# One streaming encoder layer: VectorE's side work in the seven-product down stage in halves, its weight differences on GpSimd

**Trace summary.** The page is one execution under the profiler, slowest core; times in us unless marked ns, Lnnn a source line. Parts: engine busy times, 40 slices in busy tenths (PEclk is TensorE's granted clock), DMA queues, the critical chain, the costliest instruction groups (busy, mean ns, idle before and its releaser), DMA issues.

```text
span 1576.7 us, 22978 instructions
## 1 busy us (share of the span) xinstructions
PE 1480.3 (94%) x7764; PEld 1230.8 (78%) x7764; DVE 1005.4 (64%) x1881; ACT 753.8 (48%) x1547; POOL 671.3 (43%) x553
## 2 busy tenths in 40 slices
PE   7998999999998999999999999999969999999975
PEld 6985787787777789978878888888857787777754
DVE  5377677778866544334586565566577777677766
ACT  5466676777676776533443434334333323322311
POOL 3301465656612441023555554465443534434434
PEclk9998999999999999999999999999979999999987
DMA  7310312112055521043223344333643234343244
GB/s 225 86 28 16 103 49 52 37 50 65 21 104 130 148 77 53 28 147 120 94 100 125 130 157 157 112 137 144 229 186 128 88 132 148 133 142 126 79 154 147
DMA packets 123884, 172.97 MB, mean 110 GB/s; under 512 B 46424, under 2 KB 95992, under 8 KB 121592
## 3 DMA queue, kind: packets, MB, share of 16 engines
q1 hardware_dynamic: 119696, 137.99, 28.2%
q10 hardware_dynamic: 4072, 33.51, 5.2%
HBM read 119.59 MB, written 51.88 MB: 109 GB/s over the span
## 4 chain that ended last, share of the span: by engine, by line
PE 57%; DVE 7%; issue 3%; ACT 3%; SPq 1%; POOL 1%; DMA 0%; DVEq 0%; ACTq 0%; POOLq 0%
PE wide L389 9%; PE wide L391 9%; PE wide L390 9%; PE paired L389 7%; PE paired L391 6%; PE paired L390 6%; PE paired L1984 4%; PE wide L1957 2%; PE paired L1968 2%; DVE t_sum L2929 2%; DVE aT_lo L2915 1%; DVE wu_lo L2915 1%; ACT aT_hi L2909 1%; DVE acc L3010 1%; DVE acc L3038 0%
## 5 line engine op out<-in xcount | busy, mean ns | idle before, releaser
L2168 POOL TENSOR_TENSOR wu_lo<-raw_u,wu_hi 128x512 fp32r<-128x512 f32 x64 | 87.5, 1387 | 158.4 <-ACT wu_hi L2163 158.4
L389 PE MATMUL paired<-w_hi,aT_hi 128*128 128x512 f32 x320 | 132.1, 413 | 1.4 <-PEq L424 1.4
L391 PE MATMUL paired<-w_hi,aT_lo 128*128 128x512 f32 x320 | 126.4, 395 | 0.0
L390 PE MATMUL paired<-w_lo,aT_hi 128*128 128x512 f32 x320 | 126.0, 394 | 0.0
L3010 DVE TENSOR_TENSOR acc<-wide,acc 128x512 f32<-128x512 f32 x116 | 79.7, 687 | 48.9 <-PE wide L391 48.9
L374 POOL TENSOR_TENSOR w_lo<-stage,w_hi 128x512 fp32r<-128x512 f32 (+1 forms) x50 | 64.4, 1305 | 99.2 <-ACT w_hi L369 99.2
L1070 ACT ACTIVATE spare<-scores,sl_key 128x768 bf16<-128x768 f32 (+2 forms) x96 | 100.1, 1042 | 11.4 <-DVE sl_key L1176 3.8
L2977 POOL TENSOR_TENSOR aT_lo<-t_sum,aT_hi 128x1024 fp32r<-128x1024 f32 x24 | 64.9, 2711 | 95.1 <-ACT aT_hi L2891 95.1
L389 PE MATMUL paired<-aT_hi,wu_hi 128*128 128x512 f32 x232 | 93.6, 403 | 11.0 <-DVE acc L3010 8.4
L2168 POOL TENSOR_TENSOR wu_lo<-w_sum,wu_hi 128x512 fp32r<-128x512 f32 x60 | 96.8, 1644 | 0.0
L390 PE MATMUL paired<-aT_lo,wu_hi 128*128 128x512 f32 x232 | 92.1, 397 | 0.0
(11 more groups left out here) (388 smaller groups left out, 4546.9 us busy)
## 6 DMA issues: line engine op xcount, KB each, us to landing
f_scratch<-f_out ACTq DMA_DIRECT2D x16, 1984.0 KB, 6.1
w_all<-f_scratch SPq DMA_DIRECT2D x32, 896.0 KB, 4.8
raw_u<-in_w_up SPq DMA_DIRECT2D x16, 1024.0 KB, 5.3
raw_d<-in_w_down SPq DMA_DIRECT2D x16, 1024.0 KB, 7.3
stage<-in_w_in SPq DMA_DIRECT2D x32, 256.0 KB, 3.3
stage<-mix_scratch SPq DMA_DIRECT2D x9, 512.0 KB, 4.0
h_scratch<-ob_h SPq DMA_DIRECT2D x9, 512.0 KB, 2.9
fn_h<-h_scratch SPq DMA_DIRECT2D x9, 512.0 KB, 4.9
```

The costliest lines, as they stand in the source:

```text
L389: nc.tensor.matmul(out, lhs[0], rhs[0], start=first, stop=False, skip_group_check=onto)
L390: nc.tensor.matmul(out, lhs[0], rhs[1], start=False, stop=False, skip_group_check=onto)
L391: return nc.tensor.matmul(out, lhs[1], rhs[0], start=False, stop=last, skip_group_check=onto)
L2168: self.nc.gpsimd.tensor_tensor(self.room.wu[1][:, s], self.source(i), self.room.wu[0][:, s].bitcast(F32), ALU.subtract).then_inc(self.lo_d ...
```

**Starting point.**

| | before |
|---|---|
| median of 3 runs | 1574.82 us (1574.28 to 1575.14) |
| the profiled execution's own time; its span | 1578.45 us; 1576.7 us |
| PE busy, of the span | 1480.3 us (94%) |
| DVE; ACT; POOL busy | 1005.4 us (64%); 753.8 us (48%); 671.3 us (43%) |
| down layer, `lo` of weight differences on POOL (L2977, 128x1024) | 24 of 2711 ns mean |
| weight differences on DVE (L2929, 128x1024) | 16 of 1278 and 14 of 1219 ns mean |
| `lo` of rows on DVE (L2915, 128x1792) | 16 of 2580 and 15 of 2358 ns mean |
| sums of banks on DVE (L3010, 128x512) | 116 of 687 and 60 of 683 ns mean |

**Reference program.**

```python
mix = jnp.concatenate([o_ret.astype(x.dtype), o_att.astype(x.dtype)], axis=-1) @ w_out
h = x + rms_norm(mix, g_post_mix)
f = rms_norm(h, g_pre_ffn) @ w_up               # 1152 tokens x 1024 -> 4096
f = jnp.square(jax.nn.relu(f)) @ w_down         # 4096 -> 1024
y = h + rms_norm(f, g_post_ffn)
```

**Patch.**

- Most differences of weight blocks (`weight_sum`) go from VectorE to GpSimd; those of the first step stay on VectorE. Each is done in two halves.
- The `lo` part of a unit's rows (`rows_lo`) is made in two halves, behind the second and the fourth bank sum of the unit before. Before, it stood as one instruction ahead of that unit's sums.
- In the last step the two normalizations stand behind the fifth and the sixth bank sum, not ahead of the sums.
- The seven products, the odd tile's two halves and the splits are in another order. `T1`, `T2` and `T4` now have one buffer and `B22` has two; each difference has a raw buffer of its own.
- The raw weights of a step are loaded up to two steps ahead. The last store of `f` is issued by SyncE, not by ScalarE.
- At the passage from the up to the down layer, two differences stand ahead of the `c22` block, and the first `rows_lo` behind it.

The changed buffer places, the signal counts that follow from the new order and the layout of `wd` are left out here.

```diff
...
-        self.t_sum = [at(f"t_sum{i}", o, [P, 2, 512]) for i, o in enumerate((16384, 20480, 40960))]
+        self.t_sum = [at(f"t_sum{i}", o, [P, 2, 512]) for i, o in enumerate((16384, 20480, 40960, 45056))]
...
     def sync(sp):
-        pass
+        store(sp, STEPS - 1)
...
-                room.down_lo(dve)
+                room.down_sums(dve, ("T3", "T1"))
             dve.wait_ge(used, products_before(n) + 6)
             dve.wait_ge(keep_done, keep5(n + 1))
             cells = block(n, A22C)
             nc.vector.tensor_tensor(cells, tiles(first[n % 2]), tiles(kept[1]), ALU.add).then_inc(formed, 1)
             square("c22", cells, x22(n + 1))
...
-                room.down_sums(dve)
+                room.down_lo(dve)
+                room.down_sums(dve, ("T2", "T4"))
             sums(n)
...
-SPLIT_ORDER = ("B11", "B21", "T1", "T3", "T2", "T4", "B22")
-PRODUCTS = (("B11", A11C, "a"), ("T1", S1C, "b"), ("B21", A12C, "c"), ("T3", S3C, "d"), ("T2", S2C, "a"), ("B22", S4C, "b"),
-            ("T4", A22C, "d"))
-SUMS = ("T1", "T3", "T2", "T4")
+FIRST_SPLITS = ("B11", "B21", "T3", "T1", "T2", "T4", "B22")
+SPLIT_ORDER = ("B11", "B21", "B22", "T3", "T1", "T2", "T4")
+PRODUCTS = (("B11", A11C, "a"), ("T3", S3C, "d"), ("B21", A12C, "c"), ("T1", S1C, "b"), ("T2", S2C, "a"), ("T4", A22C, "d"),
+            ("B22", S4C, "b"))
+SUMS = ("T3", "T1", "T2", "T4")
...
-                sp.wait_ge(d_lo, COMB * d)
+                sp.wait_ge(d_lo, split_at(d - 1, "B22"))
+                sp.wait_ge(t_done, sum_at(d - 1, "T4"))
...
-            if d < LAST_STEP:
-                weights_in(sp, d + 1)
+            if d == 0:
+                weights_in(sp, 1)
             rows_in(sp, d, 3)
             if d < LAST_STEP:
                 rows_in(sp, d + 1, 0)
                 rows_in(sp, d + 1, 1)
+                if d + 2 <= LAST_STEP:
+                    weights_in(sp, d + 2)
                 odd_rows_in(sp, d + 1)
...
-    def rows_lo(dve, u):
+    def rows_lo(dve, u, n):
         d, k = units[u]
         dve.wait_ge(f_hi, u + 1)
         out, raw = (room.fT_odd, raw_odd[:]) if k == ODD_TILE else (fT[pair(d, k) % 2], raw_f[pair(d, k) % 2])
-        nc.vector.tensor_tensor(out[1], raw, out[0].bitcast(F32), ALU.subtract).then_inc(f_lo, 1)
-
-    def weight_sum(dve, d, w):
-        dve.wait_ge(d_in, 32 * (d + 1))
-        if w == "T4":
-            dve.wait_ge(d_lo, split_at(d, "T1"))
-        elif d >= 1:
-            dve.wait_ge(d_lo, split_at(d - 1, {"T1": "T4"}.get(w, w)))
+        op = nc.vector.tensor_tensor(out[1][:, n], raw[:, n], out[0][:, n].bitcast(F32), ALU.subtract)
+        if n == 1:
+            op.then_inc(f_lo, 1)
+
+    def weight_sum(eng, d, w, n):
+        eng.wait_ge(d_in, 32 * (d + 1))
+        if d >= 1:
+            eng.wait_ge(d_lo, split_at(d - 1, w))
+            eng.wait_ge(t_done, T_DONE + len(SUMS) * d)
         else:
-            dve.wait_ge(used, OVER + 5)
+            eng.wait_ge(used, OVER + 5)
         if w in ("T2", "T4"):
-            dve.wait_ge(t_done, sum_at(d, {"T2": "T1", "T4": "T2"}[w]))
+            eng.wait_ge(t_done, sum_at(d, {"T2": "T1", "T4": "T2"}[w]))
         x, y = {"T1": (source["B12"], source["B11"]), "T3": (source["B12"], source["B22"]),
                 "T2": (source["B22"], t_sum["T1"][:]), "T4": (source["B21"], t_sum["T2"][:])}[w]
-        nc.vector.tensor_tensor(t_sum[w][:], x, y, ALU.subtract).then_inc(t_done, 1)
+        return eng.tensor_tensor(t_sum[w][:, n], x[:, n], y[:, n], ALU.subtract)
...
-        rows_lo(dve, 0)
-        weight_sum(dve, 0, "T1")
-
-    def down_sums(dve):
-        for w in ("T3", "T2"):
-            weight_sum(dve, 0, w)
+        rows_lo(dve, 0, 0)
+        rows_lo(dve, 0, 1)
+
+    def down_sums(dve, names):
+        for w in names:
+            weight_sum(dve, 0, w, 0)
+            weight_sum(dve, 0, w, 1).then_inc(t_done, 1)
...
-                for w in {1: ("B11", "B21"), 2: ("T1", "T3"), 3: ("T2", "T4"), ODD_TILE: ("B22",)}.get(k, ()):
+                for w in {1: ("B11", "B21", "B22"), 2: ("T3",), 3: ("T1", "T2", "T4")}.get(k, ()):
                     weights_hi(act, d + 1, w)
...
-        for d in range(LAST_STEP + 1):
-            for w in SPLIT_ORDER:
-                pool.wait_ge(d_hi, split_at(d, w))
-                s = slot(d, w)
-                nc.gpsimd.tensor_tensor(s[1], source[w] if w in source else t_sum[w][:], s[0].bitcast(F32),
-                                        ALU.subtract).then_inc(d_lo, 1)
+        def split(d, w):
+            pool.wait_ge(d_hi, split_at(d, w))
+            s, x = slot(d, w), source[w] if w in source else t_sum[w][:]
+            for n in range(2):
+                op = nc.gpsimd.tensor_tensor(s[1][:, n], x[:, n], s[0][:, n].bitcast(F32), ALU.subtract)
+            op.then_inc(d_lo, 1)
+
+        def sums(d, names):
+            for w in names:
+                weight_sum(pool, d, w, 0)
+                weight_sum(pool, d, w, 1).then_inc(t_done, 1)
+
+        for w in FIRST_SPLITS:
+            split(0, w)
+        for d in range(1, LAST_STEP + 1):
+            sums(d, ("T3", "T1"))
+            for w in ("B11", "B21", "B22"):
+                split(d, w)
+            sums(d, ("T2", "T4"))
+            for w in ("T3", "T1", "T2", "T4"):
+                split(d, w)
...
-            add(c11, b["a"], u, 0, zero)
-            add(c22, b["b"], u, 1, zero)
-            add(c11, b["c"], u, 2, False)
-            add(c22, b["d"], u, 3, False)
-            add(acc_u[k], b["a"], u, 4, zero)
-            add(c12, b["b"], u, 5, zero)
-            add(c21, b["d"], u, 6, zero)
+            for i, (cells, name, opens) in enumerate(((c11, "a", zero), (c22, "d", zero), (c11, "c", False), (c22, "b", False),
+                                                      (acc_u[k], "a", zero), (c21, "d", zero), (c12, "b", zero))):
+                add(cells, b[name], u, i, opens)
+                between(i)
...
-        weight_sum(dve, 0, "T4")
+        def beside(u, d, k):
+            def between(i):
+                if i in (1, 3):
+                    rows_lo(dve, u + 1, i // 2)
+                if i in (4, 5) and d == LAST_STEP and k >= 1:
+                    normalize(2 * k - 6 + i)
+            return between
+
         for u, (d, k) in enumerate(units):
-            if u + 1 < len(units):
-                rows_lo(dve, u + 1)
-            if d == LAST_STEP and 1 <= k < ODD_TILE:
-                normalize(2 * k - 2)
-                normalize(2 * k - 1)
             if k != ODD_TILE:
-                add_pair(u, d, k)
+                add_pair(u, d, k, beside(u, d, k))
                 if d == LAST_STEP:
                     spread(u, k)
             else:
+                if u + 1 < len(units):
+                    rows_lo(dve, u + 1, 0)
+                    rows_lo(dve, u + 1, 1)
                 add_odd(u, d, 0)
                 add_odd(u, d, 1)
-            if d < LAST_STEP:
-                for w in {1: ("T1", "T3"), 2: ("T2",), 3: ("T4",)}.get(k, ()):
-                    weight_sum(dve, d + 1, w)
...
-                for m, (x, y) in enumerate(((("B11", 0), ("B21", 1)), (("B22", 2), ("T3", 0)))):
+                for m, (x, y) in enumerate(((("B22", 2), ("T3", 0)), (("B11", 0), ("B21", 1)))):
...
```

More of the change, by code:

```diff
@@ L2085, in __init__ @@
         piece = lambda v, k: [u[:, 1024 * k:1024 * (k + 1)].rearrange("p (n c) -> p n c", n=2) for u in v]
-        self.wd = {"B11": (piece(xb, 0), piece(flat, 5)), "T1": (piece(xb, 1), piece(flat, 6)),
-                   "T3": (piece(xb, 2), piece(flat, 7)), "B21": (piece(xb, 3), [v[:] for v in late]),
-                   "T2": (piece(flat, 2),), "B22": (piece(flat, 3),), "T4": (piece(flat, 4),)}
+        self.wd = {"B11": (piece(xb, 0), piece(flat, 5)), "T3": (piece(xb, 1), piece(flat, 6)),
+                   "B21": (piece(xb, 2), piece(flat, 7)), "B22": (piece(xb, 3), [v[:] for v in late]),
+                   "T1": (piece(flat, 2),), "T2": (piece(flat, 3),), "T4": (piece(flat, 4),)}
         rows = lambda v, first, j: [u[:, first:first + 2 * j * P].rearrange("p (n c) -> p n c", n=2) for u in v]
-        self.fT = [rows(flat, 0, 7), rows(wu, 2 * KH * P, 7)]
+        self.fT = [rows(flat, 0, 7), rows(wu, PAIR, 7)]
         self.fT_odd = rows(wu, 8 * KH * P, 3)
@@ L2093, in __init__ @@
         w_all = at("w_all", 106496, [P, 2, SLOTS * KH * P])
-        self.raw_f = [w_all[:, :, KH * P * s:KH * P * s + 7 * P] for s in (0, 6)]
+        self.raw_f = [w_all[:, :, i:i + PAIR] for i in (0, 8 * KH * P - PAIR)]
         self.raw_odd = at("raw_odd", 147456, [P, 2, 3 * P])
-        self.t_sum = [at(f"t_sum{i}", o, [P, 2, 512]) for i, o in enumerate((16384, 20480, 40960))]
+        self.t_sum = [at(f"t_sum{i}", o, [P, 2, 512]) for i, o in enumerate((16384, 20480, 40960, 45056))]
         acc = [at(f"acc{i}", o, [P, D]) for i, o in enumerate(
@@ L2099, in __init__ @@
         self.acc = [v[:] for v in acc] + [stage[:, 1]]
-        extra = at("acc_extra", 45056, [P, D])
```

(43 more changed lines are left out.)

**Outcome.** Change in run time: -2.3%.

The changed kernel takes 1538.20 us (median of 4 runs, 1537.74 to 1539.62), against 1574.98 us before. The ratio is 0.9766, with a 95% interval from 0.9749 to 0.9783, so the change saves 36.8 us. The profiled execution took 1538.04 us, with a span of 1536.2 us.

What follows compares the result with a forecast made beforehand. PE was taken to bound the down layer, held back by VectorE's in-order side jobs. Savings of 26 us at boundaries, 10 us in the last step and 6 us at the entry sum to 42 us: 1533 us, range 1519 to 1553 us.

Steps and rivals of the forecast that it cites:

- The boundary term: At the seven down-step boundaries: T4 leaves the serial chain, so 2.1 us wait and 1.7 us clock each go, about 26 us.
- The rows are ready about 1 us before the odd tile ends.: At a step boundary: by the old trace's durations, the next rows are ready about 1 us before the odd tile ends.
- GpSimd keeps up: In each down step: eleven GpSimd operations at about 2.9 us, some 32 us in about 44 us, so it should keep up.
- The way to a slower kernel: In seven steps: GpSimd as pacer stretches each from 48 to 50 us, giving about 1589 us; slower by over 0.2%: 0.07.
- The last step: Normalizations behind the fifth sum no longer block banks (PE waits 13.5 us); VectorE and GpSimd then pace; about 10 us.
- The entry: At the down layer's start: first bank copy (11.6 us wait) comes sooner, first pair later; about 6 us gained.

**Why the prediction was right, and where its sizes were off.**

**Outcome.** The forecast was 1533 us, from 1519 to 1553 us; 1538.2 us was measured. It had summed 42 us: 26 us at the seven passages from one down step to the next (the boundaries), 10 us in the last step and 6 us at the entry to the down layer. The traces, divided at PE's first matmul of down step 1 and of step 7, show 6.5 us saved ahead of the first point, 23.8 us in the six steps between and 7.8 us behind the second. Of the first part 1.1 us belongs to the first boundary. Of the last, about 1.7 us is the clock behind the last boundary: the first pair's sums were done 12.9 us behind that point in the kernel before and 11.3 us in the changed one, with mean granted clocks of 0.72 and 1.00 over the first 6 us. Sorted as the forecast was, that is about 26.6 us at the boundaries, 6.1 us in the last step and 5.4 us at the entry.

**The main cause.** The time came from the boundaries, as forecast: the difference T4 no longer stands ahead of the copies and the split of the next step's rows. With all of the change kept but the differences put back on VectorE, T4 behind the fourth pair, the kernel took 1575.0 us, as before. With T4 moved one pair earlier in that kernel, on the same engine, it took 1547.2 us. The kernel before with that one move alone took 1559.7 us. So it is T4's place in the order of the work that counts most, not the engine that makes it: that GpSimd makes all these differences is worth a further 9.0 us (1547.2 to 1538.2 us).

**The boundary term, 7 x 3.8 us.** It counted 2.1 us of wait and 1.7 us of lower clock each. A step fell from 47.7 to 43.7 us on average. In the kernel before, the step behind the first boundary kept its clock at 1.00 and took 46.3 us, and the five others took 47.9 to 48.0 us, so the clock did cost 1.6 us wherever it fell. At the first boundary 1.0 of the 2.1 us stayed. GpSimd has that step's T4 done late, and ScalarE idles 1.15 us for it ahead of the copy of T4. By the timeline of the changed kernel, GpSimd ahead of that boundary, ScalarE and VectorE at it:

```profile
1175.08 5.07 POOL L2931 TENSOR_TENSOR t_sum<-raw_d 128x512 f32<-128x512 f32 x4 [14.80 <-DMA raw_d<-in_w_down]
...
1195.14 1.06 ACT L2892 ACTIVATE aT_hi<-t_sum 128x1024 fp32r<-128x1024 f32 x1 [1.15 <-POOL t_sum L2931]
1196.10 1.69 ACT L2910 ACTIVATE aT_hi<-w_all 128x1792 fp32r<-128x1792 f32 x1
...
1197.82 4.11 DVE L2916 TENSOR_TENSOR aT_lo<-w_all,aT_hi 128x896 fp32r<-128x896 f32 x2 [1.54 <-ACT aT_hi L2910]
```

So GpSimd's lag, which the forecast feared, shows at one boundary of seven. It begins with the load: GpSimd stood idle for 14.80 us until the raw weights of step 1 were there, and has worked without a pause above 0.2 us since.

**"The rows are ready about 1 us before the odd tile ends."** This step of the forecast, on the next step's rows at a boundary, failed. They are ready just as it ends: PE loses 0.06 us. The sum had used 2.75 us for the row split, the old trace's time of one whole instruction; in halves it takes 3.86 us. It is the halves that cost this, more than GpSimd's new work. With the split put back whole, and GpSimd at the same splits beside it, it took 2.70 us and the rows were ready 1.2 us early; with the differences back on VectorE, but the split in halves, it took 4.10 us. The gain held with nothing to spare.

**GpSimd keeps up.** The forecast was some 32 us of GpSimd work in a step of about 44 us; the trace has 33.7 us in a step of 43.7 us. The way to a slower kernel, GpSimd as the pacer, did not come about.

**The last step.** The forecast gave its gain to the normalizations, which stood ahead of the bank sums. Its 10 us came to about 6 us, and the mechanism was only in part the one it named. With the normalizations put back ahead the last step lost 3.0 us; with the row split put back whole and ahead of the sums it lost 7.4 us, more than with any other edit. The forecast had not seen that the row split in its old place makes the bank sums wait for ScalarE, whose copy of the rows comes behind the squares of the finished pair. Both stand ahead of the sums in VectorE's timeline of the kernel before:

```profile
1513.94 2.02 DVE L2915 TENSOR_TENSOR aT_lo<-w_all,aT_hi 128x1792 fp32r<-128x1792 f32 x1 [2.85 <-ACT aT_hi L2909]
1515.88 2.47 DVE L3038 SCALAR_TENSOR_TENSOR acc<-acc,fn_st,fn_gain 128x1024 f32<-128x1024 f32 x2
1518.28 0.68 DVE L3010 TENSOR_TENSOR acc<-paired,acc 128x512 f32<-128x512 f32 x1
```

PE still waits twice 4.2 us for bank sums, and from one pair's squares to the next it takes 15.7, 15.7 and 13.8 us where it took 17.6, 17.3 and 14.6 us. That VectorE and GpSimd would then pace these units, as the forecast said, is what the changed kernel shows:

```profile
1483.32 1.28 DVE L3053 SCALAR_TENSOR_TENSOR acc<-acc,fn_st,fn_gain 128x1024 f32<-128x1024 f32 x1
1484.68 2.39 POOL L3010 TENSOR_TENSOR acc<-acc,fn_h 128x1024 f32<-128x1024 f32 x1 [5.88 <-DVE acc L3053]
1485.12 3.04 DVE L3053 SCALAR_TENSOR_TENSOR acc<-acc,fn_st,fn_gain 128x1024 f32<-128x1024 f32 x1
```

The second normalization takes 3.04 us beside GpSimd's addition, the first 1.28 us; the three additions of VectorE that end the pair take 3.55 us beside the next one, where they took 1.90 us before.

**The entry.** The forecast was 6 us, a sooner first bank copy less a later first pair. Both came: the wait for the copy fell from 11.6 to 5.1 us, and a new wait of 2.1 us stands ahead of the first pair. A third term that was not named, PE's wait for a last sum of the up layer, fell by 1.0 us (2.7 to 1.7 us). Together that is 5.4 us.

**What to carry to other kernels.**

When PE waits a little at every step for one operand, walk the chain of waits back through the in-order queues and ask of each link whether it needs what it stands behind. Here a copy of rows stood behind a copy of a weight difference only because of the order on ScalarE, and making that difference one pair earlier, on the engine that already made it, brought 15.7 of 36.8 us. A duration of the old trace holds for the instruction as it stood there. Made in two halves, the row split took 3.86 us where the whole took 2.70 us beside the same GpSimd work, and the chain that was summed with the old 2.75 us came out 1.1 us too short.

**What the runs showed of the hardware that was not expected.**

The same half of a row split (128x896, two inputs in SBUF) on VectorE took 1.08 us beside an idle GpSimd and 2.14 us beside a busy one; bank sums, with one input in PSUM, took 0.68 to 0.69 us either way. In the changed kernel, the timeline of VectorE:

```profile
1249.36 2.14 DVE L2916 TENSOR_TENSOR wu_lo<-w_all,wu_hi 128x896 fp32r<-128x896 f32 x1
...
1467.86 1.08 DVE L2916 TENSOR_TENSOR wu_lo<-w_all,wu_hi 128x896 fp32r<-128x896 f32 x1
1468.85 0.69 DVE L3028 TENSOR_TENSOR acc<-paired,acc 128x512 f32<-128x512 f32 x1
```

GpSimd is at work on differences during the first (from 1246.76 us, for 5.91 us) and idle during the second. The Trainium skill, "SBUF — State Buffer", section "Who interferes with whom", says that a VectorE instruction with two SBUF inputs contends with a GpSimd instruction that reads SBUF, and one with at most one SBUF input, outside its two-port modes, does not; this trace agrees, with 1.08 against 2.14 us and 0.68 to 0.69 us throughout. Beside GpSimd's splits the two halves lost more (3.86 us, against twice 1.08 us alone) than the whole row split did (2.70 us, against 2.02 us alone); why was not tested.

TensorE's clock does not fall behind each wait alike. In the kernel before, at six of the seven boundaries, the 6 us behind a wait of about 2.1 us show a mean granted clock of 0.72, between the levels of 1.2 and 2.4 GHz; behind the first, just as long, it is 1.00. With the differences back on VectorE and T4 late, the waits are 3.5 us and the clock falls behind the first four boundaries (mean 0.50 to 0.76 over the next 6 us), but stays at 1.00 behind the last three, where a step is 47.7 to 47.8 us against 49.1 to 50.6 us. So 1.7 us of clock for each wait, as the prediction had counted, held at six of the seven boundaries of the kernel before, and is no constant of a wait. The Trainium skill, "TensorE: Matmul & The Clock Gate", section "What's actually happening", says that the clock is set by how busy TensorE was recently and that the point of transition varies; this case's rows agree with both, the falls behind waits with the first and the unequal clocks behind equal waits with the second. Which wait costs clock, no run here shows.
